# A third token buffer, four projection tiles cast in the front, and mixer banks by product, in a two-batch encoder on eight cores

**Profiler page.** How to read it: one execution, slowest core, us unless ns; L and a number is a source line. 1 busy time by engine, 2 the same in 40 slices (tenths; PEclk the granted TensorE clock), 3 DMA queues, 4 the chain that set the end, 5 groups by cost and what they waited for, 6 DMA issues and landing times.

```text
span 2982.5 us, 62279 instructions; the slowest of 8 cores (2963.4 to 2982.5 us)
## 1 busy us (share of the span) xinstructions
PE 2841.6 (95%) x20608; PEld 1908.8 (64%) x20608; DVE 1854.7 (62%) x3727; ACT 1568.6 (53%) x2753; POOL 1055.4 (35%) x1380
## 2 busy tenths in 40 slices
PE   5888999999999999998998899999999999999998
PEld 3645666666666666665676766666666666666666
DVE  4645873774365587456725558847854667864973
ACT  3436773985445677466643426625632335653762
POOL 3455775664543477622202213302310001321321
PEclk8999999999999999999999999999999999999999
DMA  7267898667867689979967422222222212222332
GB/s 207 70 215 231 274 284 276 187 181 212 268 212 213 199 269 277 300 215 265 293 217 174 154 65 82 80 73 71 77 84 75 71 54 82 79 83 67 109 126 58
DMA packets 189562, 486.90 MB, mean 163 GB/s; under 512 B 21440, under 2 KB 67904, under 8 KB 188736
## 3 DMA queue, kind: packets, MB, share of 16 engines
q1 hardware_dynamic: 189104, 482.90, 52.9%
q10 hardware_dynamic: 144, 0.02, 0.0%
HBM read 374.85 MB, written 108.00 MB: 162 GB/s over the span
## 4 chain that ended last, share of the span: by engine, by line
PE 77%; DMA 8%; DVE 4%; ACT 4%; issue 3%; POOL 2%; SPq 1%; DVEq 0%; ACTq 0%; POOLq 0%
PE PS L1906 35%; PE PS L1878 22%; PE PS L1930 8%; DMA XTB<-xtok_s 3%; PE PS L1952 2%; DMA P_s<-ZOB 2%; PE PS L1596 2%; DMA XR<-xT_p 1%; PE PS L1615 1%; PE PS L1793 1%; DVE SCRF L1385 1%; PE PS L1805 1%; PE PS L1647 1%; ACT ZOB L803 1%; ACT SCRF L1012 1%
## 5 line engine op out<-in xcount | busy, mean ns | idle before, releaser
L1906 PE MATMUL PS<-HR,WBF 128*128 128x344 bf16 (+3 forms) x8448 | 1262.8, 310 | 7.7 <-DVE SCRF L1356 6.8
L1356 DVE SCALAR_TENSOR_TENSOR SCRF<-PS,fcw_t,SCRF 128x342 f32<-128x342 f32 (+3 forms) x2112 | 1071.3, 567 | 253.3 <-ACT SCRF L1012 250.8
L1906 PEld LDWEIGHTS PS<-HR,WBF 128*128 128x128 bf16 x8448 | 818.3, 97 | 433.8 <-issue 10.3
L1557 POOL TENSOR_TENSOR BR<-SCRF 128x341 bf16<-128x341 f32 (+2 forms) x528 | 439.6, 835 | 1232.3 <-ACT SCRF L997 1202.1
L1012 ACT ACTIVATE SCRF<-PS,fcb_t,fcw_t 128x342 f32<-128x342 f32 (+3 forms) x1056 | 615.3, 635 | 402.0 <-PE PS L1906 343.8
L1878 PE MATMUL PS<-BR,WBF 128*128 128x342 bf16 (+3 forms) x5040 | 756.9, 309 | 9.6 <-POOL WBF L1452 4.1
L1878 PEld LDWEIGHTS PS<-BR,WBF 128*128 128x128 bf16 x5040 | 492.0, 98 | 260.9 <-issue 12.6
L1330 DVE TENSOR_TENSOR XR<-PS,XR 128x342 f32<-128x342 f32 (+2 forms) x360 | 178.7, 511 | 503.9 <-PE PS L1878 503.7
L1930 PE MATMUL PS<-HR,WBF 128*128 128x343 bf16 (+4 forms) x2304 | 343.2, 308 | 9.2 <-DVE BR L1391 9.2
L1930 PEld LDWEIGHTS PS<-HR,WBF 128*128 128x128 bf16 x2304 | 222.4, 97 | 128.9 <-issue 14.7
L997 ACT ACTIVATE SCRF<-SCRF 128x341 f32<-128x341 f32 (+2 forms) x528 | 257.1, 487 | 27.6 <-DVE SCRF L1356 25.2
(11 more groups left out here) (151 smaller groups left out, 1935.1 us busy)
## 6 DMA issues: line engine op xcount, KB each, us to landing
WBF<-wd_up SPq DMA_DIRECT2D x132, 512.0 KB, 3.4
XTB<-xtok_s SPq DMA_DIRECT2D x128, 512.0 KB, 6.5
WSR<-up_w SPq DMA_DIRECT2D x88, 512.0 KB, 6.7
Z_s<-ZOB SPq DMA_DIRECT2D x128, 256.0 KB, 6.1
WBF<-wd_dn SPq DMA_DIRECT2D x44, 704.0 KB, 4.2
wd_up<-WBF SPq DMA_DIRECT2D x44, 512.0 KB, 7.9
WBF<-wd_mc SPq DMA_DIRECT2D x24, 768.0 KB, 4.5
WSR<-dn_w SPq DMA_DIRECT2D x32, 512.0 KB, 7.2
```

Source lines behind the costliest of these rows:

```text
L1356: eng.scalar_tensor_tensor(out=dst[:, 0:n_], in0=PS[:, b * 512 + tap:b * 512 + tap + n_], scalar=fw[:, tap, j:j + 1], in1=dst[:, 0:n_], op ...
L1557: eng.tensor_tensor(out=BIG[:, i, t0 - o0:t1 - o0], in0=SG[u % 2][:, 0:n_], in1=CV[u % 3][:, 0:n_], op=ALU.mult).then_inc(*pool_done.tick( ...
L1906: m = eng.matmul(bank(b, hn), lhsT=wb[:, hf * 1024 + c * 128:hf * 1024 + (c + 1) * 128], rhs=H[:, c, t0 - 1 - hb:t1 + 1 - hb], start=(c == ...
```

**Starting point.**

| | us |
|---|---|
| median of 3 runs | 2979.13 |
| lowest, highest | 2977.48, 2989.66 |
| profiled execution, its own time | 2984.11 |
| its span on the slowest core | 2982.5 |
| spans of the 8 cores | 2963.4 to 2982.5 |
| TensorE (PE) busy | 2841.6 (95%) |
| VectorE (DVE) busy | 1854.7 (62%) |
| ScalarE (ACT) busy | 1568.6 (53%) |
| GpSimd (POOL) busy | 1055.4 (35%) |
| DMA, mean | 163 GB/s |

**Computes.**

```python
def mixer_ab(h, w_in, sgu_gain, w_s, b_s, w_out):        # layer 0
    p = h @ w_in
    u, v, f = gelu(p[..., :512]), gelu(p[..., 512:1024]), p[..., 1024:]
    v = rmsnorm(v.reshape(Bn, S, 4, 128), sgu_gain)
    s = einsum('hpq,bnqhd->bnphd', w_s, chunks_of_128(v)) + b_s
    ff = fftn(f.reshape(Bn, S, 4, 128), axes=(1, 3), norm='ortho').real
    return concatenate([u * s, ff], -1) @ w_out

def mixer_c(h, w_in, conv_w, conv_b, w_out):             # layer 1
    gate_b, gate_c, z = split(h @ w_in, 3)
    return (gate_b * dwconv3(gate_c * z, conv_w, conv_b)) @ w_out

def conv_ffn(h, w_up, conv_w, conv_b, w_down):           # after either
    hu = dwconv3(h @ w_up, conv_w, conv_b)
    return (silu(hu[..., :2816]) * hu[..., 2816:]) @ w_down

for l in range(2):
    x = x + (mixer_ab, mixer_c)[l](rmsnorm(x, norm_mix[l]), ...)
    x = x + conv_ffn(rmsnorm(x, norm_ffn[l]), ...)
return rmsnorm(x, final_norm)
```

**Change tried.** The two tables become one buffer `GB`, which also serves as a third token buffer; loads of token rows wait for the row three before and are issued one slot further ahead, and the tables are loaded again after the last row. In the first phase the casts start two units earlier and reach four output projection tiles in the place of two; `cast_ahead` works three tiles ahead in the first of the two projections, and eight staging loads in the place of three stand between the tables of the Fourier transform. In `mc` of the short input product `c` has bank 0, `z` banks 1 and 2, and `b` banks 3 to 5.

```diff
-    gainbc = nc.alloc_sbuf_tensor("gainbc_t", [128, 512], F32)
-    bsbc = nc.alloc_sbuf_tensor("bsbc_t", [128, 512], F32)
+    GB = nc.alloc_sbuf_tensor("GB", [128, 1024], F32)
+    gainbc, bsbc = GB[:, 0:512], GB[:, 512:1024]
...
-    XT = [XTB[:, i * 1024:(i + 1) * 1024] for i in range(2)]
+    XT = [XTB[:, 0:1024], XTB[:, 1024:2048], GB[:, :]]
...
     def cast_at(n):
         j, pc = flat[n][:2]
-        return 3 * (j - 2) + pc - pieces(j)[0][0]
+        return 3 * (j - (3 if tiles[j][0] == "oab" else 2)) + pc - pieces(j)[0][0]
...
         def load_xt(i):
-            if i >= 2:
-                q.wait_ge(pool_done, ("xn", i - 2))
+            if i >= 3:
+                q.wait_ge(pool_done, ("xn", i - 3))
+            elif i == 2:
+                q.wait_ge(dve_done, ("st", 1, 15))
             else:
                 q.wait_ge(pe_done, ("dft", 11))
-            eng.dma_start(out=XT[i % 2], in_=xtok[:, i, :]).then_inc(*xt_in[i % 2].tick(i))
+            eng.dma_start(out=XT[i % 3], in_=xtok[:, i, :]).then_inc(*xt_in[i % 3].tick(i))
...
             if it and it[0] == "z":
-                if it[1] + 3 < 128:
-                    load_xt(it[1] + 3)
+                if it[1] + 4 < 128:
+                    load_xt(it[1] + 4)
             elif it:
                 j = it[1]
                 if j == 0:
                     load_zb(0)
+                    for dst, src in ((gainbc, gainbc_d[:, :]), (bsbc, bsbc_d[:, :])):
+                        eng.dma_start(out=dst, in_=src).then_inc(*gb_in.tick("all"))
                     load_tb(0)
...
                     issued[0] = stored[0] = 4
+                    for i in range(3):
+                        stage_piece()
                     load_tf(1)
                     for i in range(3):
                         stage_piece()
                     load_tf(2)
+                    for i in range(2):
+                        stage_piece()
                     load_tf(3)
                     stage_piece()
                     load_xt(0)
...
-                        if g == 2:
-                            load_xt(2)
+                        if g in (0, 2):
+                            load_xt(2 + g // 2)
                         background(g)
...
         def cast_ahead(ph, u):
             j = ph.w0 + u // 3 + 2
+            if tiles[ph.w0][0] == "oab" and fresh[ph.w0]:
+                j += u // 3 < 6
+                if j < ph.w0 + 4 or u >= 18:
+                    return
             if u == 0:
                 casts(ph.w0 - 2)
...
-                    if pi == 1 and u >= 14:
-                        casts(u - 13)
+                    if pi == 1 and u >= 12:
+                        casts(u - 11)
...
-        def take(by, *key):
+        def take(by, *key, own=()):
             b = ring["next"] % ring["size"]
-            ring["next"] = b + 1
+            if own:
+                b = own[0]
+            else:
+                ring["next"] = b + 1
             if used[b]:
                 q.wait_ge(frees[b], ("free", b, used[b] - 1))
...
                     for nm, by, off in (("c", act_done, 1024), ("z", dve_done, 2048), ("b", dve_done, 0)):
-                        b = take(by, nm, pi, u)
+                        own = {"c": (0,), "z": (1 + u % 2,), "b": (3 + u % 3,)}[nm] if slab == "p" else ()
+                        b = take(by, nm, pi, u, own=own)
```

More of the change, by code:

```diff
@@ L286, in build_once @@
     w_out = [sem("w_out%d" % i, 16) for i in range(4)]
-    xt_in = [sem("xt_in%d" % i, 16) for i in range(2)]
+    xt_in = [sem("xt_in%d" % i, 16) for i in range(3)]
+    gb_in = sem("gb_in", 16)
     z_out = [sem("z_out%d" % i, 16) for i in range(2)]
@@ L787, in item_square @@
         def item_square(i):
-            q.wait_ge(xt_in[i % 2], i)
+            q.wait_ge(xt_in[i % 3], i)
             if i >= 2:
@@ L795, in item_square @@
                 q.wait_ge(pool_done, ("xn", i - 2))
-            eng.activation(out=XN[i % 2], in_=XT[i % 2], func=AF.Square, scale=float(D ** -0.5),
+            eng.activation(out=XN[i % 2], in_=XT[i % 3], func=AF.Square, scale=float(D ** -0.5),
                            accum_out=stat[:, c:c + 1]).then_inc(*act_done.tick(("ms", i)))
@@ L1248, in scale_v @@
                         q.wait_ge(pe_done, ("end", pi - 1))
+                        q.wait_ge(gb_in, "all")
                     if u >= 3:
@@ L1485, in item_scale @@
                               op0=ALU.mult).then_inc(*pool_done.tick())
-            eng.tensor_copy(out=XN[i % 2], in_=XT[i % 2]).then_inc(*pool_done.tick(("xn", i)))
+            eng.tensor_copy(out=XN[i % 2], in_=XT[i % 3]).then_inc(*pool_done.tick(("xn", i)))
         def bg(g):
```

**After the run.** The kernel now needs 1.3% less time.

The changed kernel takes 2942.35 us against 2979.9 us of the kernel before in the same comparison; the ratio is 0.9865, with a 95% interval of 0.9837 to 0.9893. That is about 40 us less by the ratio, 32 to 49 by its interval, and 37.5 us by the medians, where 13 were predicted.

What follows compares the result with a forecast made beforehand. The prediction took TensorE to bound the kernel, with only its idle time and lowered clock to be won. Its terms, 9 - 1 + 5 = 13 us off 2979, gave 2966 us, range 2955 to 2978.

Steps and rivals of the forecast that it cites:

- the worth of the third token buffer: Output projections, Fourier step of the tokens: loads get two slots to land, removing about 5 of TensorE's 7.0 us wait.
- The clock: Where the change acts, TensorE's lowered clock was named with its idle time as all that can be won; no size given.
- Four projection tiles cast early: First phase: four tiles cast instead of two move about 1.5 MB of reads and take 3 of 3.9 us of waits.
- 1 us given back in the first phase: Tail of the first phase, where GpSimd also multiplies gated units: the added casts and loads cost 1 us.
- Three banks of its own for the mixer's gate product: Short input's mixer: TensorE gets three units instead of two for a bank to be freed, winning 5 of 9.2 us.
- The mixer's DMA share of 0.80: Short input's mixer, first half: this share was said to limit what else can be won; no size in us.
- The way to the other side: Mixer: ScalarE empties product c's one bank late, 0.5 us on each of 48 units, costing 24 us; time 2995 us.

**Why the prediction was wrong.**

The direction was right, the size was not: 13 us were forecast (2966 us, range 2955 to 2978), and 37.5 by the medians (2979.9 to 2942.35 us), 40 by the ratio, were measured. The step that failed is the worth of the third token buffer: it was counted at 5 us in the projections and at nothing elsewhere, and with its earlier issue it was worth about 21 us over the whole kernel.

The main cause of the outcome, and the largest of the three parts, is the extra slot of lead that the third token buffer permits: each load of a token row is issued one row earlier. With this part alone the ratio to the kernel before was 0.9930, 21 us (14 to 28) less; the medians were 2961.25 and 2977.44 us. With two token buffers and the old lead, the early casts and the banks kept, 29 of the 40 us came back (20 to 38); with three buffers but the old lead 26 came back (16 to 36). Before, ScalarE stood 104.2 us in 29 waits for token rows, after the change in none.

Point by point:

- **The third buffer takes 5 of the 7.0 us that TensorE waits for ScalarE's eviction in the output projections, and nothing elsewhere.** This is the step that failed. The term for the output projections was about right: the wait fell from 7.0 to 2.6 us, and with the extra lead alone the two projections took 78.9 in place of 84.0 us. But the same late loads struck again in the first up-projection of each feed-forward layer, and this was left out of the sum. That phase went from 170.8 to 162.3 us in layer 1 and from 168.5 to 163.4 in layer 0, 13.5 us together, and with the lead alone it took 163.6 and 162.7 us, so nearly all of it is the lead's. The waits there were in sight before the change. From 270 to 770 us ScalarE stood 40.2 us in 13 waits for token rows. TensorE's own waits had other names: in the kernel before, its 3.3 us wait near the beginning of layer 1's up-projection is labelled as VectorE's, VectorE had waited 6.10 us for ScalarE, and only ScalarE's 5.04 us name the token load. The prediction followed the wait to the load in the output projections alone.
- **The clock was named as something to be won and given no term.** Of the up-projections' 13.5 us, 2.8 and 1.7 us were lost at the lower clock level before and none after; the two output projections gave 2.3 more. Together 6.8 us. Where the up-projection of layer 1 begins, an idle time of 3.28 us was followed by 32 matmuls in 7.60 us in place of 4.67, so the clock took back nearly as much again.
- **Four projection tiles cast early take 3 of the 3.9 us of waits for GpSimd's casts; with the buffer 9 us in the projections, 1 us given back in the first phase.** The casts' wait fell from 3.9 to 1.3 us, as forecast. The two output projections gained 11.5 us, and the first phase, where 1 us was to be paid, became 1.6 us shorter; it was 179.6 us with the casts put back and 179.3 with them, so they cost next to nothing there and the shortening is not theirs. With the casts put back the kernel lost about 14 us (3 to 25), 4.8 of them in the first projection. The reads moved ahead of the projections were less than the 1.5 MB of the prediction: 0.75 to 1.25 MB by the issues before 184 us. Mechanism right, size somewhat low.
- **Three banks of its own for the mixer's gate product take 5 of the 9.2 us that TensorE waits for its bank.** The mixer's halves gained more than the whole wait: 94.2 to 87.0 and 94.1 to 90.5 us, 10.9 together, with TensorE busy for 87.00 of 87.00 us. With the common ring put back the halves were 94.0 and 93.4 us, so the banks account for the first half's gain and for 2.9 us of the second's; with late loads put back instead they were 88.0 and 92.1. After the change TensorE's waits for a bank are gone from both halves, and the rows gave no ground for counting only about half of them.
- **The mixer's DMA share of 0.80 limits what else can be won.** It did not: the share went to 0.93 in a shorter stage.
- **The way to the other side, ScalarE late with product `c` in its single bank**, would have given 2995 us and did not come about: TensorE waits for nothing in either half of the mixer.

The terms against the measured ones: output projections and first phase 8 against 13.1 us, mixer 5 against 10.9, the first up-projections of the feed-forward layers 0 against 13.5. Of the remaining 5.5 us, 1.3 lie in the down-projection that follows in layer 1, which took 85.7 us before, 84.4 after and 86.0 with two buffers again, 3.2 in the long input's first phase, and 0.6 in the mixer's output projections.

Three things are not settled. Undoing the parts one by one costs 29, 14 and 17 us, 60 in sum where the whole is 40; each is uncertain by 9 to 12 us, so whether the parts help each other is not shown. How much of a row's lateness is its own transfer and how much its place in the queue was tried by loading half of each row, with two buffers and the old lead: the time fell by 15 us by the ratios (18 by the medians), but the up-projection of layer 1 only from 169.8 to 167.0 us. The row's own bytes are thus not the whole of it, and how it divides stays open. And the 3.2 us of the long input's first phase may be no more than the difference of two profiles: between the eight cores of one profile the stretch of that phase differs by 7 to 8 us.

**What to carry to other kernels.**

When work in the background shares an in-order engine with the main work, a late background load is paid by the main work, in a wait that carries another engine's name; follow each such wait back until it ends at a transfer, and look for the same transfer in every stage, not only in the one that is being studied. A further buffer is worth what the earlier issue that it permits is worth; here, with the lead left as it was, it was worth next to nothing. Where a wait is for a bank's release and the time of one further unit covers it, count the whole wait, and where the clock is seen to fall behind idle time, count that as a term of its own.

**What the runs showed of the hardware.**

A load of a token row of 512 KB took 6.5 us in the median from issue to landing in the kernel before, 6.7 us in the one with two buffers again, and a load of half the bytes took 5.2 us in the latter's place. The landing is thus far from proportional to the bytes. The Trainium skill, in "SBUF — State Buffer", section "The DMA setup-cost knee", describes a transfer as a fixed part of about 2 us plus bytes over 436 GB/s; an estimate by that page is 3.2 us for 512 KB. The trace shows twice this in stretches that move 186 to 290 GB/s, and the measurement decides. The Trainium skill, in "DMA: Bandwidth & Descriptors", section "Rules for kernel authors", advises to issue a DMA early and wait for it late; the two kernels that differ only in when the token loads are issued agree with it, and put 26 us on it here.

The clock falls behind idle time that is short. Between the first output projection and the end of the first up-projection (181 to 434 us) the cores lost 6.2 us in the mean at the lower of the two levels, 1.2 GHz in place of 2.4, and 1.1 us after the change, with TensorE's idle time there down from 20.4 to 9.5 us. In the 10 us around the 3.28 us of idle time at 1045.64 us the granted clock was 0.73. That the clock has these two levels and that recent activity sets which is granted is also what the Trainium skill says in "TensorE: Matmul & The Clock Gate", section "Part 1: The HAM clock gate", and the two rates in the trace, a matmul start every 145 and every 285 ns, agree with it.

TensorE in the first mixer half of the short input ran at 1.00 of its clock and 100% busy for 87 us while the DMA engines moved 288 GB/s at a share of 0.93. Its matmuls started 145 ns apart in the median, as in the long input's mixer, where the DMA engines moved 57 GB/s at a share of 0.18: the heavy traffic slowed no matmul.
